# Twenty norm tiles transposed by DMA instead of by TensorE

### Which function is being tuned?

```python
h = rmsnorm(x, norm_mix_g)                 # first norm
proj = h @ w_in                            # u for S5, v for pooling
y_s5 = S5(u)   # scan of complex states, gelu, gate y * sigmoid(y @ w_glu)
y_pool = pool(v)                           # means over 2, 4, 8, 16 tokens, a map, a scale
x = x + concat(y_s5, y_pool) @ w_out
h = rmsnorm(x, norm_ffn_g)                 # second norm
gate, val = causal_conv3(h @ w_up)         # d_ff 2816
x = x + (gelu(gate) * val) @ w_down
y = rmsnorm(x, norm_final_g)
```

### Which lines change?

Four tiles of the first norm of blocks 1, 2 and 3 and four of the second norm of blocks 0 and 1 are written to `hT` and `h2` by a transposing DMA from SBUF to SBUF, issued by SyncE. TensorE's transposes and ScalarE's copies of these tiles go, as do their turns in the ring of PSUM banks. Block 0's first norm, blocks 2 and 3's second norm and the decode rows stay with TensorE.

```diff
+        def norm1_tr(b):                       # SyncE
+            e.wait_ge(s_i, 8 * b)
+            for t in range(4):
+                n = t1(b, t)
+                e.wait_ge(s_xn1, n + 1)
+                e.dma_start_transpose(out=hT[:, :, t * 128:(t + 1) * 128], in_=xn1[n % 2][:]).then_inc(s_xt1[n % 2], 16)
+        def norm2_tr(b):
+            for t in range(4):
+                if b == 1 and t == 0:
+                    e.wait_ge(s_shst, 16)
+                    e.wait_ge(s_xt2, 64)
+                e.wait_ge(s_xn2, 4 * b + t + 1)
+                e.dma_start_transpose(out=h2[b][:, :, t * 128:(t + 1) * 128], in_=xn2[t][:]).then_inc(s_xt2, 16)
...
         u_out(0)
         u_in(0)
+        norm1_tr(1)
         e.wait_ge(s_kev, 1)
...
         u_out(1)
+        norm1_tr(2)
         u_in(1)
         y_out(0)
...
             if b < last:
                 u_in(b + 1)
+            if b + 2 <= last:
+                norm1_tr(b + 2)
+            if b == 2:
+                norm2_tr(0)
+            if b == 3:
+                norm2_tr(1)
             if b < last:
                 y_out(b)
...
         def in_proj(b, ms):                    # TensorE
-            e.wait_ge(s_te1, t1(b, 3) + 1)
+            for p in range(2):
+                e.wait_ge(s_xt1[p], 16 * xt1(t1(b, 3), p))
...
-        norm1_tr(1, 0)
-        norm1_tr(1, 1)
         chunk_states(0)
-        norm1_tr(1, 2)
-        norm1_tr(1, 3)
         in_proj(1, range(8))
...
-            if b == last:
-                norm2_tr(b - 2)
             gate_proj(b - 1)
...
         def normed1(n):                        # ScalarE
             if n >= 2:
-                e.wait_ge(s_tr1, n - 1)
+                wait_transposed1(e, n - 2)
...
-        evac_tr1(1, 0)
         normed1(6)
-        evac_tr1(1, 1)
         normed1(7)
-        evac_tr1(1, 2)
-        evac_tr1(1, 3)
...
             if b == last:
-                for t in range(4):
-                    evac_tr2(b - 2, t)
+                e.wait_ge(s_xt2, 128)
+                e.activation(out=h2[2][:, :, 0:2], in_=h2[1][:, :, BT - 2:BT], func=AF.Copy)
             tanh_gate(b - 1)
```

More of the change, by code:

```diff
@@ L242, in build_program @@
     s_wdn = sem("wdn")
-    s_xd = [sem("xd%d" % i) for i in range(4)]
+    s_xd = s_stg[4:8]
     s_yst = [sem("yst%d" % i) for i in range(4)]
@@ L253, in build_program @@
     s_sie, s_syg, s_sth, s_sqs = sem("sie"), sem("syg"), sem("sth"), sem("sqs")
+    s_xt1 = [sem("xt1_%d" % i) for i in range(2)]
+    s_xt2 = sem("xt2")
     s_c2, s_gelu, s_fif, s_gx, s_sq3, s_wsc, s_xn3 = (sem(n) for n in ("c2", "gelu", "fif", "gx", "sq3", "wsc", "xn3"))
@@ L275, in build_program, with wait_transposed1 @@
     x1rows = lambda n: NS if n == SAMP1 else 128
-    SAMP2 = 12
-    t2 = lambda b, t: 4 * b + t + (1 if b == last else 0)
+    SAMP2 = 4
+    t2 = lambda b, t: 4 * (b - 2) + t + (1 if b == last else 0)
+    xt1 = lambda n, p: len([m for m in range(4, n + 1) if m != SAMP1 and m % 2 == p])
+    def wait_transposed1(e, n):
+        if n < 4 or n == SAMP1:
+            e.wait_ge(s_tr1, n + 1 if n < 4 else 5)
+        else:
+            e.wait_ge(s_xt1[n % 2], 16 * xt1(n, n % 2))
     u8t = lambda b: u8b if b == 1 else u8
@@ L296, in turns_in @@
             turn(("i", b, m), s_iev, 8 * b + m + 1)
-    def turns_tr1(b, ts):
-        for t in ts:
-            turn(("tr1", b, t), s_te1, t1(b, t) + 1)
     def turns_four(name, b, freed_by):
@@ L315, in build_program @@
     turn(("k",), s_kd, 1, 2)
-    turns_tr1(1, range(4))
     turns_in(1, range(8))
-    turns_tr1(2, range(4))
     turns_four("pm", 0, s_pev)
@@ L322, in build_program @@
             turns_in(b + 1, range(4))
-        if b == last:
-            turns_tr2(b - 2)
         turns_four("gl", b - 1, s_mix)
@@ L330, in build_program @@
         if b == 1:
-            turn(("tr1", "s"), s_te1, SAMP1 + 1)
+            turn(("tr1", "s"), s_te1, 5)
             turn(("i", "s"), s_sie, 2)
[L333 to L340, removed]
+        turns_op(b - 1, (0, 1, 2))
         if b == 1:
@@ L572, in transposes @@
             ins.then_inc(done)
[L574 to L577, removed]
         def norm2_tr(b):
@@ L707, in _ @@
         ins.then_inc(s_kmm)
-        norm1_tr(1, 0)
-        norm1_tr(1, 1)
         chunk_states(0)
-        norm1_tr(1, 2)
-        norm1_tr(1, 3)
         in_proj(1, range(8))
         within_chunks(0)
-        norm1_tr(2, 0)
-        norm1_tr(2, 1)
         from_states(0)
-        norm1_tr(2, 2)
-        norm1_tr(2, 3)
         pool_map(0)
@@ L739, in _ @@
                 ins.then_inc(s_sgl)
-            if 2 <= b < last:
-                norm2_tr(b - 2)
             if b == 1:
@@ L745, in _ @@
                 transposes(("tr1", "s"), xn1[SAMP1 % 2], NS, s_tr1)
-                e.wait_ge(s_te1, SAMP1 + 1)
+                e.wait_ge(s_te1, 5)
                 take(("i", "s"))
@@ L751, in _ @@
                 ins.then_inc(s_si)
-            if b + 2 <= last:
-                norm1_tr(b + 2, 0)
-                norm1_tr(b + 2, 1)
             if b == 1:
@@ L757, in _ @@
             out_proj(b - 1, 0)
-            if b + 2 <= last:
-                norm1_tr(b + 2, 2)
-                norm1_tr(b + 2, 3)
             out_proj(b - 1, 1)
@@ L825, in _ @@
         e.wait_ge(s_yg, 4 * NBLK)
-        e.wait_ge(s_te2, 8)
+        e.wait_ge(s_xt2, 128)
         up(0)
@@ L889, in normed1, with evac_tr1 @@
             if n >= 2:
-                e.wait_ge(s_tr1, n - 1)
+                wait_transposed1(e, n - 2)
             e.activation(out=xn1[n % 2][0:r, :], in_=x1t(n)[0:r, :], func=AF.Copy, scale=rstd[0:r, n:n + 1]).then_inc(s_xn1)
[L893 to L898, removed]
+        def evac_tr1(t):
+            e.wait_ge(s_tr1, t + 1)
+            e.activation(out=hT[:, :, t * 128:(t + 1) * 128], in_=bank(t).bitcast(BF16).rearrange("p (k n) -> p k n", k=8), func=AF.Copy).then_inc(s_te1)
         def evac_in(b, ms):
@@ L942, in square2 @@
             c = 17 + 4 * b + t
-            if b > 0:
+            if b > 2:
                 e.wait_ge(s_tr2, t2(b - 1, t) + 1)
+            elif b > 0:
+                e.wait_ge(s_xt2, 64 * b)
             else:
@@ L981, in evac_tr2 @@
             c0 = t * 128 + (2 if b >= 2 else 0)
-            if b == 1 and t == 0:
-                e.wait_ge(s_shst, 16)
-            if t == 3 and b in (1, 2):
+            if t == 3 and b == 2:
                 e.activation(out=h2[b + 1][:, :, 0:2], in_=src[:, :, 126:128], func=AF.Copy)
@@ L1011, in _ @@
         for t in range(4):
-            evac_tr1(0, t)
+            evac_tr1(t)
         for k in range(4, 8):
@@ L1052, in _ @@
         evac_in(1, range(4, 8))
-        evac_tr1(2, 0)
         normed1(10)
-        evac_tr1(2, 1)
         normed1(11)
         gelu_y(0)
-        evac_tr1(2, 2)
-        evac_tr1(2, 3)
         evac_pool(0)
@@ L1089, in _ @@
                 e.activation(out=thS[:], in_=rb(("gl", "s"))[:, 0:4 * NS].rearrange("p (k n) -> p k n", k=4), func=AF.Tanh, scale=0.5).then_inc(s_sth)
-            if 2 <= b < last:
-                for t in range(4):
-                    evac_tr2(b - 2, t)
             if b == 1:
-                e.wait_ge(s_tr1, SAMP1 + 1)
+                e.wait_ge(s_tr1, 5)
                 e.activation(out=hTs[:], in_=rb(("tr1", "s")).bitcast(BF16).rearrange("p (k n) -> p k n", k=8)[:, :, 0:NS], func=AF.Copy).then_inc(s_te1)
@@ L1101, in _ @@
             if b + 2 <= last:
-                evac_tr1(3, 0)
                 normed1(n3 + 2)
-                evac_tr1(3, 1)
                 normed1(n3 + 3)
-                evac_tr1(3, 2)
-                evac_tr1(3, 3)
             if b < last:
@@ L1130, in _ @@
                 e.wait_ge(s_xas, 1)
-                e.wait_ge(s_tr1, 17)
+                wait_transposed1(e, 16)
                 e.activation(out=xn1[0][0:NS, :], in_=xs2[0:NS, :], func=AF.Square, scale=1.0 / 32.0, accum_out=stat[0:NS, 33:34]).then_inc(s_sqs)
@@ L1525, in _ @@
             r = NS if t == "s" else 128
-            e.wait_ge(s_xd[j % 4], 16 * (j // 4 + 1))
+            e.wait_ge(s_xd[j % 4], 16 * (j // 4 + 2))
             e.wait_ge(s_dn, j + 1)
```

### Where does the old version spend its time?

The page is one execution under the profiler, slowest core; times in us unless marked ns, Lnnn a source line. Parts: engine busy times, 40 slices in busy tenths (PEclk is TensorE's granted clock), DMA queues, the critical chain, the costliest instruction groups (busy, mean ns, idle before and its releaser), DMA issues.

```text
span 737.5 us, 12296 instructions; the slowest of 8 cores (730.8 to 737.5 us)
## 1 busy us (share of the span) xinstructions
PE 661.0 (90%) x4464; PEld 319.1 (43%) x4464; DVE 478.4 (65%) x452; ACT 403.5 (55%) x611; POOL 198.3 (27%) x187
## 2 busy tenths in 40 slices
PE   0667858999797998999999999999999999999995
PEld 0334424555344343444444444444444444444442
DVE  5999948778893654677767777777777732243222
ACT  5976675664859645777676776767655111111111
POOL 2892210100321122443433433233232210000000
PEclk9995969999999899999999999999999999999999
DMA  8926935391695240764454432122200633234311
GB/s 244 336 71 138 208 94 221 97 282 59 192 313 173 76 169 10 177 139 106 115 116 114 103 98 86 59 86 72 72 1 1 207 115 115 89 115 147 114 58 57
DMA packets 38266, 92.99 MB, mean 126 GB/s; under 512 B 5312, under 2 KB 15408, under 8 KB 38176
## 3 DMA queue, kind: packets, MB, share of 16 engines
q1 hardware_dynamic: 31920, 80.52, 33.6%
q0 software_dynamic: 6288, 11.70, 9.0%
HBM read 78.60 MB, written 22.96 MB: 138 GB/s over the span
## 4 chain that ended last, share of the span: by engine, by line
PE 77%; DVE 9%; DMA 6%; issue 3%; SPq 3%; ACT 2%; DVEq 0%; POOL 0%; ACTq 0%; POOLq 0%
PE ps L820 42%; PE ps L866 21%; PE ps L665 5%; PE ps L592 4%; DMA sb_x<-x 2%; PE ps L653 2%; SPq L405 1%; SPq L422 1%; DMA um<-sb_uJ 1%; DVE sb_Gp L1201 1%; DMA ym<-sb_yg 1%; ACT sb_h L986 1%; DVE sb_pt L1270 1%; PE ps L571 1%; DVE sb_pt L1303 1%
## 5 line engine op out<-in xcount | busy, mean ns | idle before, releaser
L820 PE MATMUL ps<-sb_h,sb_w_up 128*128 128x512 bf16 x1408 | 315.8, 379 | 3.4 <-ACT sb_h L986 3.4
L1350 DVE SCALAR_TENSOR_TENSOR sb_cvt<-ps,sb_vecs,sb_cvt 128x1023 f32<-128x1023 f32 (+1 forms) x88 | 112.8, 1282 | 93.6 <-ACT sb_cvt L1149 93.6
L820 PEld LDWEIGHTS ps<-sb_h,sb_w_up 128*128 128x128 bf16 x1408 | 112.7, 97 | 129.5 <-issue 5.3
L1149 ACT ACTIVATE sb_cvt<-ps,sb_vecs 128x1024 f32<-128x1024 f32 (+1 forms) x88 | 105.4, 1200 | 100.1 <-PE ps L822 57.1
L1649 POOL TENSOR_TENSOR sb_actT<-sb_cvt 128x1024 bf16<-128x1024 f32 (+1 forms) x44 | 103.7, 2357 | 204.1 <-DVE sb_cvt L1352 194.8
L866 PE MATMUL ps<-sb_w_dn,sb_actT 128*128 128x512 bf16 x704 | 152.3, 379 | 0.0
L1352 DVE SCALAR_TENSOR_TENSOR sb_cvt<-ps,sb_vecs,sb_cvt 128x1022 f32<-128x1022 f32 x88 | 112.8, 1282 | 9.2
L866 PEld LDWEIGHTS ps<-sb_w_dn,sb_actT 128*128 128x128 bf16 x704 | 68.7, 98 | 83.1 <-issue 0.4
L1546 POOL TENSOR_SCALAR sb_stae<-sb_stat 128x1 f32<-128x1 f32 (+2 forms) x43 | 15.2, 354 | 289.1 <-ACT sb_yo L1191 136.1
L1191 ACT ACTIVATE sb_yo<-sb_xd 128x1024 f32<-128x1024 f32 (+1 forms) x17 | 18.0, 1057 | 123.4 <-DVE sb_xd L1532 123.4
L975 ACT ACTIVATE sb_w_up<-sb_wsd,sb_vecs 128x256 bf16<-128x256 f32 x152 | 64.2, 498 | 0.0
(11 more groups left out here) (225 smaller groups left out, 618.0 us busy)
## 6 DMA issues: line engine op xcount, KB each, us to landing
sb_wsd<-w_up SPq DMA_DIRECT2D x38, 512.0 KB, 3.9
sb_x<-x SPq DMA_DIRECT2D x22, 512.0 KB, 7.4
x<-sb_x SPq DMA_DIRECT2D x16, 512.0 KB, 4.9
sb_xd<-x SPq DMA_DIRECT2D x16, 512.0 KB, 4.0
y<-sb_yo SPq DMA_DIRECT2D x16, 512.0 KB, 2.9
sb_w_dn<-w_down POOLq DMA_DIRECT2D x22, 256.0 KB, 5.0
sb_stg<-w_in SPq DMA_DIRECT2D x8, 512.0 KB, 13.6
sb_x1b<-x SPq DMA_DIRECT2D x6, 512.0 KB, 8.9
```

The lines of the kernel that those rows point to most:

```text
L820: ins = e.matmul(o[:, i * 512:(i + 1) * 512], lhsT=w, rhs=h2[2 * u + i][:, k, 0:512], start=(k == 0), stop=(k == 7))
L1149: e.activation(out=cvt[:, n % 2, gv, 0:1024 - c0], in_=bank(2 * pair(h), 2)[:, c0:1024], func=AF.Identity, scale=cw(ch, 2), bias=cb(ch)).t ...
L1350: STT(out=c1, in0=p1, scalar=cw(ch, 1), in1=c1, op0=ALU.mult, op1=ALU.add).then_inc(o.up(s_v))
```

### How long did it take before?

| | before |
|---|---|
| time, median of 3 runs | 739.14 us |
| span of the profiled execution (slowest core) | 737.5 us |
| spans of the 8 cores | 730.8 to 737.5 us |
| TensorE busy | 661.0 us (90%) |
| VectorE busy | 478.4 us (65%) |
| ScalarE busy | 403.5 us (55%) |
| GpSimd busy | 198.3 us (27%) |
| moved by DMA | 92.99 MB |
| TensorE busy from 66 to 112 us / 112 to 228 us | 34.27 us / 103.31 us |
| TensorE busy from 304 to 737 us | 425.35 of 433 us |

### What did the forecast say?

The prediction took a chain through all engines and SyncE's queue to bound the first 228 us, then TensorE's FFN; +6 +6 +12.5 -5 = +19.5 us on 739.1 gave 759 us, 80% between 741 and 795.

### Did it help?

Slower: a run takes 4.3% more time than it did.

After the change the kernel takes 771.56 us (median of 4 runs, 770.39 to 773.73) against 739.03 us beside it: 1.0429 times as long, 95% interval 1.0400 to 1.0457. The profiled execution has a span of 770.3 us, 32.8 us more than before.

The account below looks back on a forecast made before the run.

Parts of the forecast that it names:

- Only the first 228 us count, the FFN keeps its length: Whole kernel: up to about 228 us a chain through all engines and SyncE's queue; the FFN after it is left alone.
- Block 1's first norm: two round trips through two buffers, +6 us: Block 1: normed1(6) waits for tile 4 to land, its own tile follows, the kd store queues behind all four: +6 us.
- the 3 to 6 us that the forecast took: Estimated time from issue to landing for a 256 KB transpose, between a 4.84 us store tail and a 7.24 us store.
- Block 2's first norm: +6 us more at block 0's gate: Block 2: transposes between u_out(1) and u_in(1), last two norms ahead of gelu_y(0); y_out(0), releasing the gate, slips +6 us.
- 5 us won from removed transposes and copies on the chain: Before the second input projection, around 172 us and near 129 us: removed work on the chain wins some 5 us.
- The gate of block 2 moves to about 214 us because the last four transposes stand behind the load of block 2's x: +12.5 us: Mixer block 3: tanh_gate(2) waits for all eight second-norm tiles, four issued behind x2_load(2); gate, products, scans, from_states(3) move +12.5 us.
- the forecast's other terms (+6 +6 -5): Block 1's first norm +6 us, block 2's first norm +6 us, removed transposes and copies on the chain -5 us.
- The place behind the load as the reason: Mixer block 3: the last four second-norm transposes, issued behind x2_load(2), which landed at 211.55 us, move the gate: +12.5 us.

### Why was the prediction right in its direction and short in its size?

The main cause of the loss: block 1's four second-norm tiles are moved in a stretch in which the 16 DMA engines are already full, and ScalarE stands still until they have landed, 22.72 us ahead of block 2's gate. With these four alone put back on TensorE the kernel took 750.39 us instead of 771.56 us. Most of the rest, some 9 us, is the first norm's twelve tiles. The forecast was 759 us, with 741 to 795 as its range.

- *Only the first 228 us count, the FFN keeps its length.* Right: the first FFN matmul moved by 33.3 us and the end by 32.8 us.
- *Block 1's first norm: two round trips through two buffers, +6 us.* Right: the second input projection started 6.1 us later (72.38 us), after a landing of 9.58 us, a norm of 1.16 us and a second landing of 3.12 us. That the size fits is in part luck: the first landing lies far outside the 3 to 6 us that the forecast took, and the store of kd, which it counted as well, is not on the chain after.
- *Block 2's first norm: +6 us more at block 0's gate.* Too high: the gate moved by 9.4 us in all, 3.3 us more than the projection. The path was another in part: the last pieces ahead of the gate are u_in(1) and the projection behind it (106.68 and 113.99 us), not y_out(0). The mechanism, ScalarE's gelu behind the norms that wait for their buffers, holds: with u_in(1) moved ahead of the transposes in SyncE's queue, the kernel stayed at 772.2 us, and the block's first matmuls waited for that gelu. With the whole first norm by DMA and the second on TensorE the kernel took 747.8 us, some 9 us over before.
- *5 us won from removed transposes and copies on the chain.* Little of it is seen: the delay shrinks from 9.0 us (block 3's input projection) to 7.6 us (block 1's output projection) where block 0's second-norm transposes stood. Those four tiles then take SyncE's queue for 7.26 us ahead of y_out(2), a term the forecast left out; it costs about 3 us net (750.39 against 747.8 us).
- *The gate of block 2 moves to about 214 us because the last four transposes stand behind the load of block 2's x: +12.5 us.* This is the step that failed, in size and in its reason. The gate ran at 233.92 us, where 214 us and the forecast's other terms (+6 +6 -5) give 221 us, and these four tiles cost some 20 us. The forecast took 3 to 6 us to landing from two stores of 4.84 and 7.24 us, although 3 us lies below both. Where the DMA share (packet time over the time of 16 engines) was 0.55, a transpose did land in 3.12 us. Here landings took up to 12.5 us, and issuing the four held SyncE for 13.96 us.
- *The place behind the load as the reason.* It mattered little: issued ahead of the load, the four took 21.6 us and the kernel 767.46 us. The place of the wait was worth about a quarter of the loss: moved to the FFN, it left runs of 758.95 to 766.59 us, because the next square and the first FFN matmul need the same tiles. What sets the time is the traffic beside them: with the four still ahead of the load, and the three 512 KB weight loads that GpSimd had issued beside them held back until the four had landed, they took 10.5 us and the kernel 757.03 us.
- *The trace before showed it.* The forecast looked at when the load landed in that stretch and not at how full the engines were: their share was 0.91 from 194 to 204 us and 1.04 from 204 to 214 us (the last figure but one of each line; by this count it can pass 1).

```profile
core 5: us, PE busy (x) PEld busy (x) DVE busy (x) ACT busy (x) POOL busy (x), PEclk, DMA share, GB/s
194.00:204.00 10.00, 6.91 (x44) 3.44 (x45) 9.56 (x13) 9.07 (x13) 2.44 (x5) 0.83 0.91 247
204.00:214.00 10.00, 9.37 (x100) 5.25 (x98) 9.06 (x9) 4.90 (x10) 1.06 (x2) 1.00 1.04 304
```

A high share is a warning and not a price: with the weight loads held back it was still 1.04 from 209 to 221 us, while the four took half the time.

That transposing is slow in itself is excluded as the main cause: plain copies of the same 256 KB in the same small pieces, with the same waits, took 768.37 us. The Trainium skill, page "Advanced Engine Details and Errata", section "X-Bar Transpose (TRN2)", says that transposing DMAs are as fast as regular ones. The landings agree with it: for the first norm's tiles their median was 3.5 us transposing and 4.7 us copying. The cost to the engines does not: the twenty transposes added 56.5 us of packet time on 16 engines, the twenty copies 40.2 us (37.4% of 770.0 us against 33.6% of 737.5 us), and each issue took 1.29 us against 0.60 us.

That loads issued by GpSimd slow transposes issued by SyncE is what the two runs with and without the held loads show (757.03 against 767.46 us). By the Trainium skill, page "DMA: Bandwidth & Descriptors", section "Issuing engines are not separate DMA queues", DMAs of all issuing engines run on the same 16 DMA engines; these two runs agree.

Open is how much of the slow stretch is due to the number of packets and how much to the bytes; no run changed one without the other. The weight loads were held back only with the four ahead of the load of x, so for the order of the kernel after, where that load is beside them too, the traffic as the cause is inferred from that run. A kernel with the transposes in a stretch with idle DMA engines was not tried.

### What carries over to other kernels?

Work that is moved from a compute engine to DMA is priced by the traffic that runs on the DMA engines in the very stretch in which it will run, and by who waits for it there; a landing time read from a quiet stretch does not carry over. Count every consumer of the moved data before moving a wait: here, with one wait gone, the next ones kept about three quarters of the loss. Where two buffers are refilled from what a DMA frees, each pair of tiles pays a whole round trip.

### What did the runs show of the hardware that was not expected?

The same 256 KB transpose added 1.9 us of packet time on all 16 DMA engines on average in the first sixteen tiles and 6.5 us in the last four, what other packets took longer included. With the engines full, a DMA's issue itself held SyncE: 7.46 us for one transpose in the kernel after, while an undisturbed one took 1.23 us. TensorE, idle from 218 to 234 us, had a granted clock of 0.50 there (1.2 of 2.4 GHz). The output projection's matmuls averaged 388 ns over the kernel after, against 379 ns before; over 256 of them that is about 2.3 us, a small part of the loss.
